# Attention scores as two 64-row tiles of 384 keys, with the sums of even and odd heads in two banks

**Profiler page.** The page is one execution under the profiler, slowest core; times in us unless marked ns, Lnnn a source line. Parts: engine busy times, 40 slices in busy tenths (PEclk is TensorE's granted clock), DMA queues, the critical chain, the costliest instruction groups (busy, mean ns, idle before and its releaser), DMA issues.

```text
span 1631.9 us, 16374 instructions
## 1 busy us (share of the span) xinstructions
PE 1398.3 (86%) x6423; PEld 777.6 (48%) x6423; DVE 613.2 (38%) x913; ACT 263.6 (16%) x553; POOL 169.6 (10%) x269
## 2 busy tenths in 40 slices
PE   2999999898097878878878749999999899999998
PEld 0545456645054444444434324454445376874443
DVE  1200227623333323323322260257777356332831
ACT  2110015502000000000000041132323412211001
POOL 0000000020311111111111110010101031200000
PEclk9999999999599999999999969999999999999999
DMA  8756120012089999999999661121011101003100
GB/s 353 309 244 238 72 103 0 1 52 112 24 361 426 426 427 425 427 426 426 426 427 426 258 263 52 58 86 54 10 52 52 52 1 52 1 1 109 46 13 39
DMA packets 31062, 298.99 MB, mean 183 GB/s; under 512 B 8846, under 2 KB 9542, under 8 KB 13223
## 3 DMA queue, kind: packets, MB, share of 16 engines
q1 hardware_dynamic: 19296, 274.74, 40.8%
q0 software_dynamic: 6368, 12.81, 2.1%
q10 hardware_dynamic: 5350, 10.81, 1.8%
HBM read 294.58 MB, written 13.18 MB: 189 GB/s over the span
## 4 chain that ended last, share of the span: by engine, by line
PE 63%; DMA 20%; DVE 10%; ACT 4%; issue 2%; POOL 1%; SPq 0%; POOLq 0%; DVEq 0%; ACTq 0%
DMA ring<-in_w_up 18%; PE ps L1222 10%; PE ps L1295 10%; PE ps L1200 4%; PE ps L1559 3%; PE ps L1300 3%; PE ps L1110 3%; PE ps L1076 3%; PE ps L1394 3%; PE ps L1054 2%; DVE arena L1888 2%; PE ps L1132 2%; PE ps L1531 1%; PE ps L1345 1%; PE ps L1390 1%
## 5 line engine op out<-in xcount | busy, mean ns | idle before, releaser
L1222 PE MATMUL ps<-ring,arena 128*64 128x256 f32 x2048 | 254.0, 411 | 60.9 <-DMA ring<-in_w_up 60.0
L1222 PEld LDWEIGHTS ps<-ring,arena 128*64 128x64 f32 x2048 | 164.4, 149 | 162.9 <-issue 107.0
L1295 PE MATMUL ps<-arena,ring 128*128 128x512 f32 x512 | 222.9, 592 | 1.6 <-ACT arena L862 1.6
L1295 PEld LDWEIGHTS ps<-arena,ring 128*128 128x128 f32 x512 | 97.2, 190 | 124.2 <-issue 122.2
L1234 PE MATMUL ps<-ring,arena 128*64 128x512 f32 x512 | 116.9, 597 | 25.3 <-issue 25.3
L834 ACT ACTIVATE arena<-ps 128x256 f32<-128x256 f32 x32 | 12.3, 385 | 490.5 <-PE ps L1222 490.5
L1798 DVE TENSOR_SCALAR arena<-arena 128x256 f32<-128x256 f32 x32 | 9.5, 297 | 193.4 <-ACT arena L834 193.4
L1234 PEld LDWEIGHTS ps<-ring,arena 128*64 128x64 f32 x512 | 40.4, 136 | 81.2 <-issue 81.2
L597 POOL DMA_INDIRECT experts_results<-arena x34 | 34.4, 1011 | 383.4 <-DVE arena L1813 382.8
L1813 DVE TENSOR_TENSOR arena<-ps,arena 128x512 f32<-128x512 f32 x32 | 22.1, 691 | 122.9 <-PE ps L1234 122.9
L1888 DVE RECIPROCAL arena<-arena 128x512 f32<-128x512 f32 x20 | 67.1, 3353 | 0.7
(11 more groups left out here) (349 smaller groups left out, 1817.4 us busy)
## 6 DMA issues: line engine op xcount, KB each, us to landing
ring<-in_w_gate SPq DMA_DIRECT2D x32, 2048.0 KB, 20.9
ring<-in_w_up SPq DMA_DIRECT2D x32, 2048.0 KB, 22.5
ring<-in_w_down SPq DMA_DIRECT2D x32, 2048.0 KB, 22.3
ring<-in_w_in SPq DMA_DIRECT2D x16, 2048.0 KB, 8.0
ring<-in_w_ada SPq DMA_DIRECT2D x12, 2048.0 KB, 15.7
ring<-in_w_out SPq DMA_DIRECT2D x4, 2048.0 KB, 8.2
arena<-experts_results POOLq DMA_DIRECT2D x4, 1024.0 KB, 8.1
arena<-in_x ACTq DMA_DIRECT2D x2, 1024.0 KB, 23.1
```

The lines of the kernel that those rows point to most:

```text
L1222: mm = pe.matmul(ps[64 * c:64 * c + 64, b, 0:256], xeT[:, u, k % 4, 64 * (k // 4):64 * (k // 4) + 64], w[:, k, 256 * c:256 * c + 256], sta ...
L1295: mm = pe.matmul(bank(b), w[:, k, c * P:(c + 1) * P], h3T[:, k, :], start=k == 0, stop=k == KD - 1)
```

**Starting point.**

| what | us |
|---|---|
| median of 3 runs | 1634.21 |
| the profiled execution's own time | 1633.67 |
| its span | 1631.9 |
| TensorE matmul busy in the span | 1398.3 |
| VectorE busy in the span | 613.2 |
| ScalarE busy in the span | 263.6 |
| first score product of block 0 starts | 236.2 |
| first product of the output projection starts | 331.3 |

**Task.**

```python
# q: (b, 512, 4 heads, 2 maps, 64)   k: (b, 768, 4, 2, 64)   v: (b, 768, 4, 128)
# q and the 512 token keys have had the rotary embedding applied
s = jnp.einsum('bqhmd,bkhmd->bhmqk', qi, k, preferred_element_type=jnp.float32) * scale
p = jax.nn.softmax(s, axis=-1)
a = p[:, :, 0] - lam * p[:, :, 1]
return jnp.einsum('bhqk,bkhv->bqhv', a.astype(v.dtype), v)      # per block of 128 queries
# then, over the 128 values of each head:
o = rms_norm(o, g_subln) * (1.0 - lambda_init)
```

**Change tried.** Queries are laid out with each map's 64 features in both halves of the partitions (`qd`), and the keys of each map with keys 0 to 383 in the lower half and 384 to 767 in the upper (`kd`). A map's scores become two products that each contract over 64 partitions, one for each half, into two banks of 384 columns. The zeros of `qz` and their memsets go. To fill the new layouts VectorE writes four additions for each of the eight rotated tiles (two for queries and one for keys before), and ScalarE two copies of each head's context keys in place of one. The sums of values go to bank 6 for even heads and bank 7 for odd ones; the turned output overwrites the bank of its own head. The squares of a head are split over two blocks and stand behind the copy of `prT`; scaling, turning and mixing the head's output each come later than before.

```diff
-        qz = at(4096, H, 2, S)
-        kT = at(8192, H, NKEY)
+        qd = at(4096, H, 2, S)
+        kd = at(8192, H, 2, NKEY // 2)
...
+        def act_squares(act, h, blocks):
+
+            act.wait_ge(sem("o_mm"), NT * (h + 1))
+            for q in blocks:
+                act_link(act, nc.scalar.activation(oh[:, 0:P], ps[:, 6 + h % 2, q * P:(q + 1) * P], ACT.Square,
+                                                   scale=rz[:, h, q, 0:1], accum_out=oss[:, h % 2, q:q + 1]))
+
         def act_subln(act, h):
 
-            act.wait_ge(sem("o_mm"), NT * (h + 1))
-            for q in range(NT):
-                act_link(act, nc.scalar.activation(oh[:, 0:P], ps[:, 6, q * P:(q + 1) * P], ACT.Square,
-                                     scale=rz[:, h, q, 0:1], accum_out=oss[:, q:q + 1]))
-            act_link(act, nc.scalar.activation(oln, oss, ACT.Ln, scale=1.0 / P, bias=eps))
-            nc.scalar.activation(orstd, oln, ACT.Exp, scale=-0.5).then_inc(sem("rms"), 1)
+            act_link(act, nc.scalar.activation(oln[:, h % 2, :], oss[:, h % 2, :], ACT.Ln, scale=1.0 / P, bias=eps))
+            nc.scalar.activation(orstd[:, h % 2, :], oln[:, h % 2, :], ACT.Exp, scale=-0.5).then_inc(sem("rms"), 1)
 
...
-            pool.wait_ge(sem("mixf_mm"), H)
-            for m in range(2):
-                o = HD * (1 - m)
-                nc.gpsimd.memset(qz[o:o + HD, :, m, :], 0.0).then_inc(sem("cleared"), 1)
-
-            pool.wait_ge(sem("cleared"), CLEARED["qz"])
             pool.wait_ge(sem("mod_rows"), 2)
-            pool.wait_ge(sem("rotary_q"), 2 * H + H)
+            pool.wait_ge(sem("rotary_q"), 8 * H)
...
-                    nc.scalar.copy(kT[:, n - H, 0:CTX], bank(4 + n % 2, CTX)).then_inc(sem("kc"), 1)
+                    for m in range(2):
+                        nc.scalar.copy(kd[0:HD, n - H, m, 0:CTX], ps[HD * m:HD * m + HD, 4 + n % 2, 0:CTX]).then_inc(sem("kc"), 1)
...
-                        nc.scalar.activation(ex[:, i % 2, m, :], banks(2 * m, NKEY), ACT.Exp, bias=nmax[:, m:m + 1],
+                        nc.scalar.activation(ex[:, i % 2, m, :].rearrange("p (z n) -> p z n", z=2), ps[:, 2 * m:2 * m + 2, 0:NKEY // 2], ACT.Exp, bias=nmax[:, m:m + 1],
                                              accum_out=zsum[:, 2 * (i % 2) + m:2 * (i % 2) + m + 1]).then_inc(sem("exps"), 1)
-                    if q == 2 and h >= 1:
-                        act_subln(act, h - 1)
                     if i >= 2:
                         act_prT(act, i - 2)
+                    if q == 2 and h >= 1:
+                        act_squares(act, h - 1, (0, 1))
+                    if q == 3 and h >= 1:
+                        act_squares(act, h - 1, (2, 3))
+                        act_subln(act, h - 1)
             act_prT(act, H * NT - 2)
             act_prT(act, H * NT - 1)
+            act_squares(act, H - 1, range(NT))
             act_subln(act, H - 1)
...
             def scores(i):
                 h, q = divmod(i, NT)
                 for m in range(2):
                     if i >= 1:
                         pe.wait_ge(sem("exps"), 2 * (i - 1) + m + 1)
-                    lq = qz[:, h, m, q * P:(q + 1) * P]
-                    pe.matmul(bank(2 * m), lq, kT[:, h, 0:512], start=True, stop=True)
-                    pe.matmul(bank(2 * m + 1, NKEY - 512), lq, kT[:, h, 512:NKEY], start=True, stop=True).then_inc(sem("scores"), 1)
+                    for z in range(2):
+                        o = slice(HD * z, HD * z + HD)
+                        pe.matmul(bank(2 * m + z, NKEY // 2), qd[o, h, m, q * P:(q + 1) * P], kd[o, h, m, :], start=True, stop=True)\
+                            .then_inc(sem(f"scores_{z}"), 1)
 
             def weigh(i):
                 h, q = divmod(i, NT)
             def attend(i):
                 h, q = divmod(i, NT)
                 pe.wait_ge(sem("prT"), i + 1)
-                if q == 0 and h >= 1:
-                    pe.wait_ge(sem("o_normed"), NT * h)
+                if q == 0 and h >= 2:
+                    pe.wait_ge(sem("mixa"), h - 1)
                 for k in range(KT):
-                    mm = pe.matmul(ps[:, 6, q * P:(q + 1) * P], prT[:, k, :], v[:, k, h * P:(h + 1) * P],
+                    mm = pe.matmul(ps[:, 6 + h % 2, q * P:(q + 1) * P], prT[:, k, :], v[:, k, h * P:(h + 1) * P],
                                    start=k == 0, stop=k == KT - 1)
                 mm.then_inc(sem("o_mm"), 1)
 
             def turn_o(h):
-                if h >= 1:
-                    pe.wait_ge(sem("mixa"), h)
+                pe.wait_ge(sem("o_normed"), NT * (h + 1))
                 for q in range(NT):
-                    pe.wait_ge(sem("o_normed"), NT * h + q + 1)
-                    mm = pe.transpose(ps[:, 7, q * P:(q + 1) * P], oz(q), IDENT)
+                    mm = pe.transpose(ps[:, 6 + h % 2, q * P:(q + 1) * P], oz(q), IDENT)
                 mm.then_inc(sem("o_turned"), 1)
 
             pe.wait_ge(sem("mod_rows"), 3)
                 weigh(i)
                 if i >= 1:
                     attend(i - 1)
-                if i % NT == 2 and i > NT:
-                    turn_o(i // NT - 1)
+                if i % NT == 0 and i > NT:
+                    turn_o(i // NT - 2)
+            turn_o(H - 2)
             attend(H * NT - 1)
             turn_o(H - 1)
...
-                if n < H:
-                    for m in range(2):
-                        o = slice(HD * m, HD * (m + 1))
-                        last = nc.vector.tensor_tensor(qz[o, n, m, :], ps[o, 2 + n % 2, :], qcos[o, :], ALU.add)
-                        last.then_inc(sem("rotary_q"), 1)
-                else:
-                    last = nc.vector.tensor_tensor(kT[:, n - H, CTX:NKEY], bank(2 + n % 2), qcos, ALU.add)
-                    last.then_inc(sem("rotary_q"), 1)
-                dve.wait_ge(sem("rotary_q"), 2 * (n + 1) if n < H else 2 * H + n + 1 - H)
+                for m in range(2):
+                    o = slice(HD * m, HD * (m + 1))
+                    for z in range(2):
+                        z_ = slice(HD * z, HD * z + HD)
+                        if n < H:
+                            keys, dst = slice(0, S), qd[z_, n, m, :]
+                        elif z == 0:
+                            keys, dst = slice(0, NKEY // 2 - CTX), kd[z_, n - H, m, CTX:]
+                        else:
+                            keys, dst = slice(NKEY // 2 - CTX, S), kd[z_, n - H, m, :]
+                        nc.vector.tensor_tensor(dst, ps[o, 2 + n % 2, keys], qcos[o, keys], ALU.add).then_inc(sem("rotary_q"), 1)
...
             def maxima(i):
                 for m in range(2):
-                    dve.wait_ge(sem("scores"), 2 * i + m + 1)
+                    for z in range(2):
+                        dve.wait_ge(sem(f"scores_{z}"), 2 * i + m + 1)
                     if i >= 1:
                         dve.wait_ge(sem("exps"), 2 * (i - 1) + m + 1)
-                    nc.vector.tensor_reduce(nmax[:, m:m + 1], banks(2 * m, NKEY), AX.X, ALU.max, negate=True).then_inc(sem("score_max"), 1)
+                    nc.vector.tensor_reduce(nmax[:, m:m + 1], ps[:, 2 * m:2 * m + 2, 0:NKEY // 2], AX.XY, ALU.max, negate=True).then_inc(sem("score_max"), 1)
 
             def scales(i):
 
                 if h >= 1:
                     dve.wait_ge(sem("o_turned"), h)
                 for q in range(NT):
-                    nc.vector.tensor_scalar(oz(q), ps[:, 6, q * P:(q + 1) * P], orstd[:, q:q + 1], rz[:, h, q, 0:1], ALU.mult, ALU.mult)\
+                    nc.vector.tensor_scalar(oz(q), ps[:, 6 + h % 2, q * P:(q + 1) * P], orstd[:, h % 2, q:q + 1], rz[:, h, q, 0:1], ALU.mult, ALU.mult)\
                         .then_inc(sem("o_normed"), 1)
 
             def mix_o(h):
                 dve.wait_ge(sem("o_turned"), h + 1)
-                nc.vector.tensor_scalar(mix_att[:, h, :], bank(7), gsub8, None, ALU.mult).then_inc(sem("mixa"), 1)
+                nc.vector.tensor_scalar(mix_att[:, h, :], bank(6 + h % 2), gsub8, None, ALU.mult).then_inc(sem("mixa"), 1)
 
             maxima(0)
             maxima(1)
                 combine(i)
                 if i + 2 < H * NT:
                     maxima(i + 2)
-                if i % NT == 1 and i > NT:
+                if i % NT == 3 and i > NT:
                     norm_o(i // NT - 1)
-                if i % NT == 3 and i > NT:
-                    mix_o(i // NT - 1)
+                if i % NT == 0 and i > NT:
+                    mix_o(i // NT - 2)
+            mix_o(H - 2)
             norm_o(H - 1)
             mix_o(H - 1)
```

More of the change, by code:

```diff
@@ L50 @@
 RING2 = 4
-CLEARED = {"cs": 1, "qscale": 3, "qz": 5, "fill": 6, "xg": 9, "stage": 10, "qs": 12, "state": 15}
+CLEARED = {"cs": 1, "qscale": 3, "fill": 4, "xg": 7, "stage": 8, "qs": 10, "state": 13}
 BROADCAST = {"lambda": 1, "gt1": 3, "ffn": 11, "rbias": 12, "postb": 13}
@@ L280, in program @@
         lame = col(94, 2)
-        oss = col(96, 4)
-        oln = col(100, 4)
-        orstd = col(104, 4)
```

(24 more changed lines are left out.)

**Effect.** Change in run time: -0.71%.

The changed kernel took 1623.08 us (median of 4 runs, 1621.14 to 1623.24), against 1633.72 us for the kernel before on the same chip (4 runs). The ratio is 0.9929, 95% interval 0.9916 to 0.9941: 10.6 us less.

The account below looks back on a forecast made before the run. The prediction took TensorE to set the attention's pace, with nothing but matmuls in the chain. Its terms, -9.3 (blocks), +2 (boundaries), 0 (opening) and -2 (tail), were summed to about -9.5 us, giving 1624.7 us, range 1617 to 1631.

Parts of the forecast that it names:

- Side-by-side tiles, the second one pass late: Attention scores: two 64-row tiles overlap, the second starting one pass late; eight instructions take about five 0.32 us passes, 1.6 us.
- 3.8 us a block: Attention, steady stretch: block falls from 4.65 to 3.8 us, as VectorE and the ScalarE loop keep part of 1.0 us saved.
- The strongest way to the other side: Attention: row tiles take turns, tile-shape changes cost 0.2 us twice in 16 blocks, dearer opening; 1638 us; chance of slower 0.05.
- Eleven blocks of that, 9.3 us: Attention, steady stretch: roughly 11 blocks at 3.8 us instead of 4.65 save 9.3 us.
- The boundaries of heads, 2 us net given back: Head boundaries: second bank removes 3 to 4 us of stalls, VectorE's scaling and waits add 5 to 6; 2 us net lost.
- The opening, no net change: Attention's opening: narrower scores give 2 us, doubled additions behind the last two products take 2 us.
- The tail, 2 us: Attention's tail: four squares of 0.47 us no longer stand ahead of the copy, saving 2 us.
- All passes on whole: After the attention: all that follows depends on its end, so the whole saving of about 9.5 us should pass on.

**Why the prediction was right, and where its steps were not.**

The forecast was 1624.7 us, and the kernel took 1623.1. The main cause of the 10.6 us is that TensorE, which sets the pace of the attention, computes a map's scores in two 64-row tiles that run side by side: a block of scores takes 1.60 us instead of 2.6, and a block of attention 3.74 us instead of 4.65. With both products of a map put on the same 64 rows, so that they can't overlap (the first 384 keys are computed twice, the others left out), scores took 2.77 us, a block 4.92 us and the kernel 1644.2 us. But the tiles need the rest of the change to pay: alone they gave 2.5 us (1631.9 us), and the second bank with the later order gave 3.7 us alone (1630.7 us).

Point by point:

- **Side-by-side tiles, the second one pass late: right.** The forecast was about five passes of 0.32 us, 1.6 us for a block's scores; measured 1.60. It came from the experts' column tiles, where no row tile was to be seen. The Trainium skill, page "TensorEngine Tiling (Array Packing)", section Tiling Modes, says that different tiles can execute weight loads and matmuls in parallel; the run with both tiles on the same rows agrees (2.77 against 1.60 us).
- **3.8 us a block: right in size (3.74), for another reason.** The 0.2 us on top of what the scores leave was put down to VectorE and to the loop over ScalarE. But where nothing stalls the chain of waits names TensorE alone. The scores became 1.05 us shorter and the block 0.91, and the rest went into changes between 64-row and 128-row products: by start times 0.06 us more from the turning to the sums and 0.09 from the sums to the next scores (the chain of waits puts 0.14 us on the turning, 0.80 us for 0.66). The same section of that page says that a change of tiling mode drains TensorE; the trace agrees so far as the two changes cost a block about 0.14 us together. The strongest way to the other side had put 0.4 us on them, a size that no row showed; besides, 16 times 0.4 us and 2 us for the opening is 8.4 us more, which leads to 1638 us only if 4.6 us come from elsewhere.
- **Eleven blocks of that, 9.3 us: too few.** Between the first and the thirteenth turning stand 12 blocks, and they saved 12 times 0.91 us, 10.9 us.
- **The boundaries of heads, 2 us net given back: wrong in sign.** The 12 blocks lost 4.6 us in the kernel before and 2.6 us in the changed one, so 2 us were gained; and 0.7 of the 2.6 us is not the boundaries' but low clock left over from the opening. The forecast saw the new wait, VectorE's scaling and mixing ahead of the step that the next turning waits for, but put 5 to 6 us on it. The trace has 0.2 us for the block of the scaling and 1.1 us for that of the mixing. The forecast also took the second bank for the whole remedy. With all the change but the four squares back ahead of ScalarE's copy the kernel took 1629.9 us, and with the tiles and the copy first but one bank 1634.6 us. Once blocks take 3.74 us, either leaves TensorE idle for 2 to 3 us at a boundary. At some of the boundaries it then worked at a lower granted clock, for 5.2 us at 0.67 in the one kernel and 5.8 us at 0.50 in the other; at others, behind as long a wait, the clock stayed at 1.00.
- **The opening, no net change: wrong by a little over 1 us.** The keys came 2.35 us later, as forecast (2). The narrower scores were to give 2 back and gave 1.1. The step that was left out is the clock. TensorE waited 5.9 us ahead of the scores, 3.6 before, and the granted clock in the opening fell from 0.85 to 0.50. With six products whose results nothing reads put into that wait it was 1.00, the opening 2.6 us shorter and the kernel 1620.2 us.
- **The tail, 2 us: mis-sized.** From the thirteenth turning to the projection it was 0.6 us (23.1 us before, 22.5 after). The block in which the squares stood ahead of the copy became 1.1 us shorter and not 2 (6.01 to 4.88 us), as a head's mixing now stalls the same block. And 0.6 us went at the very end: the transposes of the last head's output now wait for all four scalings at once, so they start 1.42 us behind the first of them instead of 0.56.
- **All passes on whole: nearly.** The projection started 12.2 us earlier, and the experts 10.5 us. Why 1.7 us were lost between them stays open. The last group of the projection took 1.7 us more, at a granted clock of 0.80; but the products ahead of it took 0.7 us less and the wait for the experts' gathered inputs 0.7 us more. And four of the further kernels, whose last group took 6.95 us as before, still needed 117.2 to 118.1 us for the whole stretch. All seven changed kernels took 117 to 119 us, and the one trace of the kernel before 116.3.

By these terms the sum is +2.35 - 1.1 - 10.9 - 2.0 - 0.6 + 1.7, 10.5 us less. The forecast's terms (-9.3, +2, 0 and -2) add up to 9.3 us less, which it took as 9.5. The total came out well because errors cancelled: the boundaries and the count of blocks were 5.6 us too pessimistic, the tail, the opening and what was given back 4.4 us too optimistic. So the close hit on the total is in part luck.

**What to carry to other kernels.**

When the engine that sets the pace gets faster, look for every wait that used to fit in a block's slack: here 2.3 us of ScalarE work ahead of one copy ate most of the gain, and the shared bank did the same from another side. Change both in one go, or each looks worth little alone. Price a wait of TensorE as idle time, and allow for a second price, work at the lower granted clock behind it: here it came behind some waits of 2 to 3 us and not behind others as long. In the opening, six products that compute nothing, put into the wait, gave 2.9 us back.

**What the runs showed of the hardware.**

Row tiles of float32 products, each two instructions, gave 2.58 / 1.60 = 1.6 times the rate and not twice, in the order lower half, upper half, lower half, upper half. The piece is as long as five passes of 0.32 us where untiled scores take eight, as if each tile's first instruction ran with the other tile's second; that order within the piece is not shown.

TensorE ran at a granted clock of 0.50 through an opening of 10.5 us in which it was busy 8.7 us, behind a wait of 5.9 us; with the wait filled it was 1.00. Inside the attention waits of one length went either way. In the kernel with one bank, the tiles and the copy first, behind 2.87 us of idleness the clock was 0.50 for 5.8 us at the first boundary, and at the second 1.00 behind 2.86 us. In the kernel with the tiles alone, behind 2.25 us each time, it was 0.68, 1.00 and 0.61 at the three boundaries. Behind the kernel before's boundaries, where TensorE waited 1.2 us at the longest, it stayed at 1.00.

In the chain of waits a turning of six 128x128 tiles took 0.66 us behind untiled scores and 0.80 to 0.81 us behind 64-row ones, whether these ran side by side or not. By start times it was 0.65 and 0.71 us, and the twelve sums between turning and next scores took 1.34 and 1.43 us, so both changes of tile shape cost something.
